# First block: modulations by row slices, bias at the copy out, the fourth gate in the router's stage, last slots shared by two experts

### Which function is being tuned?

```python
def adaln(cond, w, b):
    mod = cond @ w + b                       # 1024 -> 3072
    shift, scale, gate = jnp.split(mod, 3, axis=-1)
    return shift[:, None, :], scale[:, None, :], gate[:, None, :]

def first_block(x, c, ...):
    cond = jax.nn.silu(c)
    for l in range(DEPTH):                   # DEPTH = 2
        shift, scale, gate = adaln(cond, ada_w[l, 0], ada_b[l, 0])
        h = rms_norm(x, mix_norm_g[l]) * (1 + scale) + shift
        if l % 2 == 0:
            y = fourier_conv_mixer(h, ...)
        else:
            y = windowed_attention(h, ...)
        x = x + gate * y
        shift, scale, gate = adaln(cond, ada_w[l, 1], ada_b[l, 1])
        h = rms_norm(x, ffn_norm_g[l]) * (1 + scale) + shift
        x = x + gate * ec_moe(h, ...)        # 16 experts, 32 tokens each
    return rms_norm(x, final_norm_g)
```

### What was edited?

- A modulation's twelve slots hold row slices now: eight slots of 128 rows by 2,048 columns for shift and scale, and four of 256 rows by 1,024 columns for the gate. Each part adds up in one PSUM bank and is copied out once.
- The selectors `part4` and `part2` have four and two columns, so that one matmul turns four (two) groups of 128 values at once: 4 matmuls in place of 16 for shift and scale, and 4 in place of 8 for the gate of modulation 2.
- For the gates 0, 1 and 3 VectorE adds the bias (a packed input) as it copies the bank out, and one matmul with `pick0` or `pick1` for each half spreads the sum, into two banks.
- The products of modulation 0 run inside the Fourier function; the first four transposes come before its turn. Two more steps of modulation 1 come before the sequence transform.
- The gate of modulation 3 goes from the attention to the second router; its four slices are loaded behind the attention's output weights.
- The last four slots of each expert stage hold one row per partition of two experts, in place of two rows of one.
- The first cut (the rounding of weights into a high and a low part) of each mixer moves: ahead of the norm or between its halves in the attention, and behind the first tile of the normalised rows in the Fourier mixer.

```diff
 NORM_STEPS = (2, 3, 6)
-ROUTER_STEPS = (5, 2, 1)
+ROUTER_STEPS = ((5, 2), (2, 0))
 ROPE_STEPS, LATE_STEPS = 2, 4
...
-    c["pick"] = np.repeat((i % 32 == 0).astype(np.float32)[:, None], P, 1)
+    for n in range(2):
+        c[f"pick{n}"] = np.repeat((i % 64 == 32 * n).astype(np.float32)[:, None], P, 1)
+    c["part4"] = (i[:, None] == 32 * np.arange(4)[None, :]).astype(np.float32)
+    c["part2"] = (i[:, None] % 64 == 32 * np.arange(2)[None, :]).astype(np.float32)
     ch = np.arange(P)[:, None] * np.arange(P)[None, :] % P
...
+def pack_gate_bias(x):
+
+    out = np.zeros((P, 3, 512), np.float32)
+    for i, m in enumerate((0, 1, 3)):
+        out[0:64:32, i, :] = np.asarray(x["ada_b"]).reshape(4, -1)[m, 2 * D:3 * D].reshape(2, 512)
+    return out.reshape(P, -1)
+
+
...
@@ -681,11 +694,13 @@
         def modulation(m, a, b):
             w = A["ada_w"][m // 2, m % 2]
             for i in range(a, b):
-                load(("ada", m, i // 2, i % 2), E.mod_half.at(m, i // 2, i % 2), half_chunk(w, i % 2, i // 2 * 512, 512))
+                k, nk, cols = (i, 1, slice(0, 2 * D)) if i < KT else (2 * (i - KT), 2, slice(2 * D, 3 * D))
+                load(("ada", m, i), E.mod_slice.at(m, i),
+                     (lambda s: s.rearrange("p (k n) -> p k n", k=nk), w[k * P:(k + nk) * P, cols].rearrange("(k p) n -> p k n", p=P)))

         def gate_bias(m):
-            load(("ada_b", m), E.mod_gate.at(m, 1),
-                 (lambda s: s[0:1, 0:D], A["ada_b"][m // 2, m % 2:m % 2 + 1][:, 2 * D:3 * D]))
+            i = (0, 1, 3).index(m)
+            load(("ada_b", m), E.gate_part.at(m), (lambda s: s[:, 0:512], A["gate_bias"][:, i * 512:(i + 1) * 512]))

...
                 for mat in ("gate", "up", "down"):
                     for kp in range(KT // 2):
+                        if (g, mat, kp) == LAST_KP:
+                            for q in range(GRP):
+                                load(("moe", layer, g, mat, kp, q), E.moe_mm.at(layer, g, mat, kp, q), *[
+                                    (lambda s, jj=jj: s[:, jj * D:(jj + 1) * D],
+                                     quad_piece(A["moe_w_" + mat][layer, g * GRP + q % 2 * 2 + jj], kp)[1][:, q // 2 * D:(q // 2 + 1) * D])
+                                    for jj in range(2)])
+                            continue
                         for j in range(GRP):
                             load(("moe", layer, g, mat, kp, j), E.moe_mm.at(layer, g, mat, kp, j),
...

         Y.dma_start(col_sb[:, :], A["cols"]).then_inc(E.cols_in, 16)
-        Y.dma_start(const_sb[:, 0:2 * P], A["consts"][:, 0:2 * P]).then_inc(E.ident_in, 16)
+        Y.dma_start(const_sb[:, 0:FIRST_IN], A["consts"][:, 0:FIRST_IN]).then_inc(E.ident_in, 16)
         modulation(0, 0, 4)
         Y.dma_start(x[:, :, :], A["x"].rearrange("a (t p) d -> p (a t) d", p=P)).then_inc(E.x_in, 16)
         modulation(0, 4, 8)
...
             piece("at", 0, i, half_chunk(A["attn_w_qkv"][0], i % 2, at_chunks[i // 2] * 512, 512))
-        modulation(3, 0, 12)
-        gate_bias(3)
+        modulation(3, 0, 8)
         for i in range(4):
             piece("at", 0, 6 + i, rows_piece(A["attn_w_out"][0], 2 * i, 2))
+        modulation(3, 8, 12)
+        gate_bias(3)
         take_back(E.rows.at("at", 0, 9, 3))
         router(1)
         experts(1)
...
-        def half_product(m, n, half, bank):
-            slot, *landed = got["ada", m, n, half]
+        def slice_product(m, i, bank):
+
+            slot, *landed = got["ada", m, i]
             T.wait_ge(*landed)
-            for k in range(4):
-                i = mm(psum[32 * k:32 * k + 32, bank, :], cond[:, half * 4 + k, :], slot[:, k * 512:(k + 1) * 512],
-                       half == 0, half == 1, tile_position=(0, 32 * k))
-            i.then_inc(*E.mod_half.inc(m, n, half))
+            for j in range(4):
+                k = i if i < KT else 2 * (i - KT) + j // 2
+                p = mm(psum[32 * j:32 * j + 32, bank, :], cond[:, k, :], slot[:, j * 512:(j + 1) * 512],
+                       i in (0, KT), i in (KT - 1, 11), tile_position=(0, 32 * j))
+            p.then_inc(*E.mod_slice.inc(m, i))

         def shift_scale(m, banks):
-            flat = part_of[m].rearrange("p a b -> p (a b)")
             if m == 0:
                 T.wait_ge(*E.cond_v.at(0))
             if m == 2:

                 T.wait_ge(*E.gate_out.at(1, 1))
-            for n in range(4):
-                if n >= len(set(banks)):
-                    T.wait_ge(*E.mod_part.at(m, n - len(set(banks))))
-                for half in range(2):
-                    half_product(m, n, half, banks[n % 2])
-                    yield
+            for i in range(KT):
+                slice_product(m, i, banks[0])
+                yield
             if m == 0:
                 T.wait_ge(E.ident_in, 16)
-            T.wait_ge(*E.mod_part.at(m, 3))
-            for k in range(16):
-                i = mm(psum[:, banks[0], k:k + 1], flat[:, k * P:(k + 1) * P], one[:, 0:1], True, True)
+            T.wait_ge(*E.mod_part.at(m))
+            for n in range(4):
+                i = mm(psum[:, banks[0], n:16:4], part_of[m][:, 0, n * P:(n + 1) * P], K("part4"), True, True)
             i.then_inc(*E.mod_cols.inc(m, 0))

         def gate(m, banks):
-            part = part_of[m]
-            flat = part.rearrange("p a b -> p (a b)")
             T.wait_ge(*E.mod_biased.at(m, 0))
-            for n in (4, 5):
-                if banks[0] == banks[1] and n == 5:
-                    T.wait_ge(*E.mod_part.at(m, 4))
-                for half in range(2):
-                    half_product(m, n, half, banks[n % 2])
-                    yield
-            T.wait_ge(*E.mod_part.at(m, 5))
+            for i in range(KT, 12):
+                slice_product(m, i, banks[0])
+                yield
+            T.wait_ge(*E.gate_part.at(m))
             if m == 2:
-                for k in range(8):
-                    i = mm(psum[:, banks[0], k:k + 1], flat[:, (16 + k) * P:(17 + k) * P], one[:, 0:1], True, True)
+                for n in range(4):
+                    i = mm(psum[:, banks[0], n:8:4], part_of[m][:, 1, n * P:(n + 1) * P], K("part2"), True, True)
                 i.then_inc(*E.mod_cols.inc(m, 1))
                 return
-            slot, *landed = got["ada_b", m]
-            T.wait_ge(*landed)
             for n in range(2):
-                if n:
-                    T.wait_ge(*E.gate_out.at(m, n - 1))
-                mm(psum[:, banks[1], :], one, part[:, 4 + n, :], True, False)
-                mm(psum[:, banks[1], :], one[0:1, :], slot[0:1, n * 512:(n + 1) * 512], False, True).then_inc(*E.mod_gate.inc(m, n))
-
-        def to_hT(u):
+                mm(psum[:, banks[1 - n], :], K(f"pick{n}"), part_of[m][:, 1, :], True, True).then_inc(*E.mod_gate.inc(m, n))
+
+        def to_hT(u, between=None):
             def turn(k, t):
                 if t and k % 4 == 0:
                     T.wait_ge(*(E.norm_dve if k else E.norm_act).at(u, "x1"))
@@ -895,6 +906,8 @@
                 turn(KT - 1, 1).then_inc(*E.hT_pe.inc(u, KT - 1))
                 return
             for k in range(KT):
+                if k == 4 and between:
+                    between()
                 if k >= 4:
                     if u < 4 and k % 2:
                         T.wait_ge(*E.hT_act.at(u, k - 4))
@@ -924,12 +937,12 @@
             if not last:
                 i.then_inc(*E.cut_used.inc(st, c, p))

-        def fourier(ahead):
+        def fourier(first, ahead):
             high, low = mix_parts
             gate_rows, shift = gate(0, [6, 7]), shift_scale(1, [6, 7])
-
-            T.wait_ge(*E.mod_biased.at(0, 0))
-            to_hT(0)
+            for _ in range(KT):
+                next(first)
+            to_hT(0, lambda: run(first))

...
             i.then_inc(*E.fc_pe.inc("var"))
+            for _ in range(2):
+                next(shift)
             for g in range(4):
...
-            for _ in range(ROUTER_STEPS[0]):
+            for _ in range(ROUTER_STEPS[layer][0]):
                 next(ahead, None)
             T.wait_ge(*E.rt_dve.at(layer, "slots"))
             for t in range(TT):
                 i = tp(psum[:, 3, t * 16:t * 16 + 16], m.slotT[0:N_EXP, t * P:(t + 1) * P])
             i.then_inc(*E.rt_pe.inc(layer, "slots"))
-            for _ in range(ROUTER_STEPS[1]):
+            for _ in range(ROUTER_STEPS[layer][1]):
                 next(ahead, None)
             sel = m.sel_r.rearrange("p t e c -> p t (e c)")

...
                 for k in range(KT):
+                    if layer and k == 2:
+                        T.wait_ge(*E.gate_out.at(3, 1))
                     if k >= 4:
                         T.wait_ge(*(E.rt_act.at(layer, ("xg", k - 4)) if k % 2 else E.rt_dve.at(layer, ("xg", k - 4))))
...
                     slots = [got["moe", layer, g, mat, kp, j] for j in range(GRP)]
+                    if (g, mat, kp) == LAST_KP:
+                        for kk in range(2):
```

(127 more changed lines are left out.)

### What does the profiler show before the change?

One profiled execution on the slowest core, in us unless ns is written; L12 is line 12 of the kernel. 1 busy time (PEld: TensorE's weight loads), 2 busy tenths in 40 slices (PEclk: granted clock), 3 DMA queues, 4 the chain that ended last, 5 costly groups with the idle time before them and its releaser, 6 DMA issues.

```text
span 2804.8 us, 29245 instructions
## 1 busy us (share of the span) xinstructions
PE 2367.4 (84%) x12262; PEld 1437.8 (51%) x12262; DVE 1132.0 (40%) x1841; ACT 829.7 (30%) x1191; POOL 1.2 (0%) x5
## 2 busy tenths in 40 slices
PE   7977766666977766676999898999999998999999
PEld 4643111112653111111888654578888884456887
DVE  2231100002661100001775555467667555536774
ACT  3331000001351000001544342544454343425542
POOL 0000000000000000000000000000000000000000
PEclk9988888888988888888999999999999999999999
DMA  9688999999629999999766431356566572224662
GB/s 334 239 328 355 421 422 421 421 421 371 226 93 387 421 421 421 421 422 379 203 194 167 150 104 61 136 150 184 192 168 192 184 205 72 81 90 144 172 189 82
DMA packets 344569, 704.42 MB, mean 251 GB/s; under 512 B 15700, under 2 KB 226900, under 8 KB 295158
## 3 DMA queue, kind: packets, MB, share of 16 engines
q1 hardware_dynamic: 344438, 702.55, 68.7%
HBM read 701.46 MB, written 1.05 MB: 250 GB/s over the span
## 4 chain that ended last, share of the span: by engine, by line
PE 62%; DMA 26%; DVE 6%; ACT 3%; issue 1%; SPq 1%; DVEq 0%; ACTq 0%
PE psum L806 60%; DMA ring<-in_moe_w_up 13%; DMA ring<-in_moe_w_down 7%; DMA ring<-in_moe_w_gate 6%; PE psum L810 2%; DVE arena L2119 2%; ACT xn L1609 1%; DVE lent_r L2119 1%; ACT arena L1609 1%; ACT ring L1609 1%; DVE arena L2130 1%; DVE ring L2119 1%; DMA ring<-in_ada_w 0%; SPq L666 0%; DVE xn L2119 0%
## 5 line engine op out<-in xcount | busy, mean ns | idle before, releaser
L806 PE MATMUL psum<-ring,arena 128*32 128x512 f32 (+2 forms) x3408 | 630.5, 691 | 261.0 <-DMA ring<-in_moe_w_up 109.2
L806 PE MATMUL psum<-lent_r 128*128 128x512 f32 (+1 forms) x3344 | 615.3, 346 | 2.0 <-DVE lent_r L2119 2.0
L806 PEld LDWEIGHTS psum<-lent_r 128*128 128x128 f32 x3344 | 528.4, 191 | 89.0 <-issue 5.8
L806 PEld LDWEIGHTS psum<-ring,arena 128*32 128x32 f32 (+2 forms) x3408 | 157.4, 130 | 734.8 <-issue 259.2
L2119 DVE TENSOR_TENSOR lent_r<-ring,lent_r 128x2048 fp32r<-128x2048 f32 (+1 forms) x162 | 354.1, 2186 | 221.6 <-ACT lent_r L1609 221.6
L1609 ACT ACTIVATE lent_r<-ring 128x2048 fp32r<-128x2048 f32 (+1 forms) x162 | 295.8, 1832 | 227.1 <-PE psum L806 227.0
L1609 ACT ACTIVATE arena<-psum 128x512 f32<-128x512 f32 (+3 forms) x114 | 67.5, 619 | 898.0 <-PE psum L806 844.4
L806 PE MATMUL psum<-ring,hT 128*128 128x512 f32 x512 | 246.9, 614 | 5.2 <-ACT arena L1609 2.8
L806 PE MATMUL psum<-lent_r,arena_r 128*128 128x512 f32 x1056 | 247.1, 395 | 0.0
L2119 DVE TENSOR_TENSOR arena<-psum,arena 128x512 f32<-128x512 f32 (+2 forms) x21 | 20.3, 978 | 518.2 <-PE psum L806 518.2
L806 PEld LDWEIGHTS psum<-lent_r,arena_r 128*128 128x128 f32 x1056 | 198.2, 188 | 48.0
(11 more groups left out here) (171 smaller groups left out, 1697.0 us busy)
## 6 DMA issues: line engine op xcount, KB each, us to landing
ring<-in_moe_w_gate SPq DMA_DIRECT2D x128, 1024.0 KB, 22.4
ring<-in_moe_w_up SPq DMA_DIRECT2D x128, 1024.0 KB, 23.9
ring<-in_moe_w_down SPq DMA_DIRECT2D x128, 1024.0 KB, 24.1
ring<-in_ffn_wi SPq DMA_DIRECT2D x176, 512.0 KB, 5.2
ring<-in_ada_w SPq DMA_DIRECT2D x48, 1024.0 KB, 9.7
ring<-in_w_in SPq DMA_DIRECT2D x46, 1024.0 KB, 5.2
ring<-in_ffn_wo SPq DMA_DIRECT2D x44, 1024.0 KB, 4.9
ring<-in_w_out SPq DMA_DIRECT2D x8, 1024.0 KB, 5.0
```

The lines of the kernel that those rows point to most:

```text
L806: return T.matmul(out, lhsT, rhs, start=start, stop=stop, **kw)
```

### What were the times without the change?

| | before |
|---|---|
| median of three runs | 2804.97 us (2801.68 to 2811.23) |
| profiled execution, its own time | 2806.11 us |
| its span in the trace | 2804.8 us |
| mean granted TensorE clock | 0.934 of full speed |
| busy, share of the span: PE, PEld, DVE, ACT | 84%, 51%, 40%, 30% |
| chain that ended last: PE, DMA, DVE, ACT | 62%, 26%, 6%, 3% |
| HBM read | 701.46 MB, 250 GB/s over the span |

### What happened to the run time?

Faster: a run takes 1.5% less time than it did.

The changed kernel took 2761.47 us (median of four runs, 2760.47 to 2765.31), the kernel before 2808.10 us (median of four). The ratio is 0.9845, 95% interval 0.9823 to 0.9867: 43.5 us less on 2805.

What follows compares the result with a forecast made beforehand. The first block was taken to alternate stages bound by TensorE's chain with two expert stages bound by the weight stream. Terms 7 + 10 + 5 + 5 + 8 - 2 = 33 us, less 2 for new waits, gave 2774 us, range 2761 to 2788.

Steps and rivals of the forecast that it cites:

- The router's term: First router: the 3.91 us turn is on the chain ahead of VectorE's top-k; with the smaller gate turn, about 5 us gained.
- The bound by the stream: Expert stages: transfers busy 0.99 of 480 us, so time won ahead of a stream's start or behind its last landing counts.
- the second router: Router ahead of the second expert stage: the fourth gate now sits there while weights arrive, a loss of 2 us.
- The feared starving of the second stream: Slower case, chance 0.02: gate slices held in the ring starve the second stream, earlier bursts wait for slots; 2815 us.
- The start: Before the first normalised rows: eight turning records for 32, half the transposes and the first cut off the chain; about 7 us.
- The Fourier stage: Fourier mixer: turn and copy wait shrink to about 0.7 us, row gates lose bias matmuls and bank wait; 10 us counted.
- the gate of modulation 1: Row gate in the Fourier stage: loses its bias matmuls and bank wait, about 3.5 us gained.
- The same gate of modulation 0: Row gate in the Fourier stage: loses its bias matmuls and bank wait, about 2.5 us gained.
- The attention: Attention: turn, four gate products and bias leave TensorE, some 13 us; the softmax chain hides part, so 8 us.
- The first tail: End of the first expert stage: of 3.63 us after the last landing, about 1.7 goes.
- the cut: Attention's first weight cut, moved earlier: 1.5 us gained, counted with the expert tails.
- the second tail: End of the second expert stage: the same saving of about 1.7 us after the last landing.

### Why was the prediction right in direction and too small?

Forecast were 2774 us, 31 us less, within 2761 to 2788; measured were 2761.5 us, 43.5 us less by the ratio 0.9845. That is the lower edge of the range: the direction was reasoned rightly, but that the time lies just inside is luck, since the largest term was out by 10 us and 4 us of the gain came from a part that the change does not touch.

**Main cause.** The largest part of the gain is the first router's stage and the expert stream behind it. The stage fell from 51.7 to 36.2 us. Before, the ring of weight slots was full when it ended, and the transfers stood still for about 10 us; after, they run through. With three copies on ScalarE and the one-column turns of modulation 2 (the matmuls that add up its sums and turn them into columns, one column each) put back into the changed kernel, the stage took 51.1 us, the transfers' share fell to 0.20 in a stretch of 10 us, and the way from the last Fourier row product to the end of the first expert stage grew by 10.4 us. From kernel to kernel that way fell by 13.5 us (516.8 to 503.3), of which 1.7 are the stage's shorter tail.

**The router's term was mis-sized: 5 us forecast, 15.5 measured (13.5 with the expert stage behind it, against 6.7).** The forecast priced the shorter turns of modulation 2 alone, as matmul time. Two things were left out. First, the kernel before had ScalarE copy three partial sums, each waiting for products, ahead of the norm in its program, and the norm began only behind the third, 7.6 us later against the last row product than in the changed kernel: with three copies put back alone the stage took 46.1 us. The chain of waits before had shown it, with a copy on the chain at 174 us just ahead of the norm's table load. Second, TensorE's clock: behind 5.2 to 5.3 us of idle time the granted clock was 0.54 over the next 10 us in the kernel before and 0.50, the lower level of 1.2 GHz, with the copies put back (1.00 in the changed kernel), and the router's product took 5.13 us before and 3.40 after. The Trainium skill says in "TensorE: Matmul & The Clock Gate", Part 1, that the slow clock is the default and activity releases it; the granted clock of 0.50 behind the idle time agrees. With the one-column turns of modulation 2 put back alone the stage grew by 7 us, 4.1 of it the turns and the rest mostly slower products behind them.

**The bound by the stream was right, its slack not measured.** It was said that what is won ahead of a stream where it starts reaches the end. The mean share of 0.99 over 480 us hid that the stream could still gain at its beginning. With the turns, the copies, or both put back, a router longer by 7.0 us cost 2.9 us at the end of the expert stage, 9.8 us cost 4.7 and 14.9 us cost 10.4: some 4 to 5 us are free and the rest is not. The change made the second router 4.9 us longer where 2 were forecast, and the expert stage behind it gave 2.6 back: from the issue of the second stream to the end of that stage the kernel took 499.0 us, 2.4 more than before. The feared starving of the second stream by the gate's slices, at 2815 us, did not come.

**The start was a little small: 7 us forecast, 9.1 measured** (7.2 to 9.1 in the six traces with the changed kernel's start). The turn, a chain of 32 matmul records, fell by 6 us, as the forecast had it within 1 us. What the forecast lacked is that the eight weight slices of modulation 0 land earlier (the last one's product starts at 28.31 and not 30.71 us).

**The Fourier stage: 10 us forecast, 4.9 measured, and the term that failed is the gate of modulation 1.** It was to give 3.5 us, by fewer matmuls and one wait less; from its last product to the last row the kernel took 23.8 us, 3.4 more than before (20.5). VectorE now adds the bias, and its addition stands behind the cut of a weight slot (its rounding into two parts) of 2.29 us, so TensorE waited 3.13 us where it had waited 0.72. The Trainium skill says in "TensorE: Matmul & The Clock Gate", in the section on the array's detail, that VectorE's queue is strictly first in, first out; the addition at 136.04 us, right behind a cut that started at 133.83, agrees. With the addition moved ahead of the cut the wait was 0.81 us and the stretch 17.5 us. Of the 6.3 us between, the order is worth 2.3: in three traces of kernels with the addition behind the cut the matmuls behind the wait kept a granted clock of 1.00, and the stretch took 19.8 us. The other 4 us are TensorE's clock, 0.50 behind the wait in the trace of the changed kernel; it fell in three of six traces with that wait. So the gate gave 0.7 us at best in place of 3.5, and the rest of the shortfall is the execution's: five traces with this code gave the whole stage a gain of 4.9 to 10.4 us, against which the forecast of 10 is not too large. The same gate of modulation 0, with nothing in front of its addition, gave 3.2 us for the 2.5 forecast.

**The attention came out right for a wrong reason.** Forecast were 8 us for it and 2 lost in the second router; measured were 10.3 and 4.9. The fourth gate was taken for a part of the gain, but with it put back into the attention the way from the attention's first product to the end of the second expert stage was 615.1 us against 615.8: what it frees in the attention it takes in the router. With one-column turns the turn of the fourth modulation takes 3.6 us more; the rest was not taken apart, and the changed kernel's attention took 113.0 to 118.6 us in other traces (127.1 before).

**The first tail and the cut were right, the second tail was not.** The last slots of each of the two expert stages, shared by two experts, were to save 1.7 us, and the earlier first cut of the attention 1.5. The way from the last landing to the end of the first expert stage fell from 8.1 to 6.4 us, and the norm ahead of the attention from 11.0 to 9.5. In the second expert stage that way fell only from 8.1 to 7.9 us: the last twelve matmul records took 3.42 us, at a granted clock of 0.55, where the same twelve of the first stage took 1.91. They took 3.4 to 3.6 us in five of the seven traces of changed kernels and 1.91 in the other two, in which the way took 6.4 us.

**Not by the change:** 4.1 of the 41.1 us between the two traces lie in the second block, which it does not touch. It took 1483.7 us in the trace before and 1476.3 to 1479.6 in the seven traces of changed kernels. One group of the same 1,056 matmuls accounts for it, with 395 ns each before and 391 after; why is open.

### What carries over to other kernels?

Ask of every copy that serves a side computation what stands behind it in the same engine's program: here three copies of 0.6 us each, which waited for products, held the start of a norm back by 7.6 us, and one addition behind a cut cost 2.3 us. Where a stream of weights waits in a full ring, look at the stretch in which it stands still and not at the mean share: that stretch is all that a shorter stage ahead of it could give here (10.4 us of 14.9). A stage that leaves TensorE idle can pay twice, once for the wait and once at the lower clock behind it: here 5.2 us of waiting and then 5.13 us for a product that took 3.40. Before a gain of some us is put down to a change, look how far the same code differs from trace to trace: here by up to 5.6 us in one stage.

### What did the hardware show that was not expected?

In the first router one-column matmuls were followed by TensorE's lower clock though the engine was busy. Behind 32 records of one column (3.7 to 4.2 us) the next eight products of the gate took 1.89 to 1.94 us, at a granted clock of 0.50 to 0.53, in all three kernels that had them, as in the kernel before; behind 8 records of four columns they took 1.06 to 1.07 us in every kernel that had those. It is not so everywhere: behind the first turn of the kernel before (32 such records, 6.97 us) the granted clock was 1.00, and behind the second turn of the kernel with all turns put back the next 24 products of Fourier weights took 5.75 us at 1.00, no longer than the 24 after them.

The same 8 MB land faster in long rows. The rates of the transfers in 40 equal parts of the first 45 us, from the transfers' view of the kernel before:

```profile
GB/s 0 65 224 155 339 335 386 404 411 401 391 384 393 406 402 399 390 384 390 384 388 386 388 390 381 391 384 388 388 388 390 381 390 395 363 362 350 350 350 415
```

The same line after:

```profile
GB/s 0 77 316 240 350 379 408 415 415 430 430 422 411 415 430 448 422 422 422 415 437 408 422 384 377 391 384 388 386 390 390 380 381 365 350 350 350 393 397 414
```

The slices with 8 KB in a row move at 408 to 448 GB/s. The chunks with 2 KB in a row moved at 381 to 411, and the Fourier weights, which start with 2 KB rows in both kernels, still do (377 to 391 right behind the slices in the line after). No run changed the length of the rows alone. The Trainium skill says in "DMA: Bandwidth & Descriptors", under "Why small descriptors are slow", that each packet carries a fixed overhead; the direction agrees: in these 45 us 8,810 packets moved 16.04 MB before, and 5,959 moved 16.88 MB after.

A wait of 3.13 us was followed by slower matmuls in three of six executions with the same code there, so a single trace does not tell whether such a wait costs the clock.
